# Activation loads on Pool's queue, the first scaling to bf16 on Pool, and a setup without a block of its own

**Profile.** One profiled execution on the slowest core, in us unless ns is written; L12 is line 12 of the kernel. 1 busy time (PEld: TensorE's weight loads), 2 busy tenths in 40 slices (PEclk: granted clock), 3 DMA queues, 4 the chain that ended last, 5 costly groups with the idle time before them and its releaser, 6 DMA issues.

```text
span 3457.0 us, 58392 instructions; the slowest of 8 cores (3433.0 to 3457.0 us)
## 1 busy us (share of the span) xinstructions
PE 3123.4 (90%) x18298; PEld 1537.1 (44%) x18298; DVE 1621.1 (47%) x2422; ACT 1464.9 (42%) x2671; POOL 789.9 (23%) x1353
## 2 busy tenths in 40 slices
PE   0669999999999999999999999999999999999985
PEld 0224545444454544445454544445444444445443
DVE  1435454544545445444545455453554445454432
ACT  0525345263524536263434526253443626355241
POOL 2433122131222112131212212121221213122131
PEclk9989999999999999999999999999999999999997
DMA  9999963755546374654546363544637475464957
GB/s 116 142 151 180 177 196 96 198 152 152 154 132 186 90 202 109 186 158 132 169 131 189 93 198 118 180 149 126 185 102 207 104 184 131 145 173 102 246 184 223
DMA packets 191047, 539.80 MB, mean 156 GB/s; under 512 B 22680, under 2 KB 61152, under 8 KB 190752
## 3 DMA queue, kind: packets, MB, share of 16 engines
q1 hardware_dynamic: 133072, 466.47, 48.8%
q0 software_dynamic: 56368, 68.78, 10.7%
q10 hardware_dynamic: 1312, 0.81, 0.1%
HBM read 519.67 MB, written 68.24 MB: 170 GB/s over the span
## 4 chain that ended last, share of the span: by engine, by line
PE 61%; DMA 13%; DVE 6%; issue 6%; POOL 5%; ACT 4%; another core or an unknown queue 1%; SPq 1%; DVEq 0%; ACTq 0%; POOLq 0%
PE psF L611 18%; PE psF L627 17%; PE psM L764 7%; PE psM L645 6%; DMA fw<-wsc 4%; DMA X<-x_prompt 3%; PE psM L657 3%; DMA y_prompt<-X 3%; PE psM L695 3%; PE psO L723 2%; PE psM L594 1%; PE psM L699 1%; DVE tmp L1076 1%; DMA wsc<-w_up 1%
## 5 line engine op out<-in xcount | busy, mean ns | idle before, releaser
L611 PE MATMUL psF<-ffnT,fw 128*128 128x512 bf16 (+1 forms) x5984 | 1349.6, 377 | 79.5 <-DMA fw<-wsc 70.7
L611 PEld LDWEIGHTS psF<-ffnT,fw 128*128 128x128 bf16 x5984 | 566.1, 100 | 725.8 <-issue 125.6
L627 PE MATMUL psF<-fw,hT 128*128 128x512 bf16 (+1 forms) x2860 | 656.1, 380 | 6.3 <-DMA fw<-wsc 5.1
L645 PE MATMUL psM<-actT,mw 128*128 128x512 bf16 (+1 forms) x2176 | 498.5, 374 | 4.8 <-ACT gbuf L836 3.1
L627 PEld LDWEIGHTS psF<-fw,hT 128*128 128x128 bf16 (+1 forms) x2860 | 276.4, 98 | 325.6 <-issue 15.1
L805 ACT ACTIVATE scr<-psF 128x512 f32<-128x512 f32 (+1 forms) x374 | 213.5, 571 | 424.0 <-PE psF L611 421.9
L1006 DVE SCALAR_TENSOR_TENSOR hT<-scr,psF 128x512 bf16<-128x512 f32 (+1 forms) x374 | 246.9, 660 | 268.6 <-PE psF L611 237.3
L1002 DVE SCALAR_TENSOR_TENSOR scr<-scr,psF 128x512 f32<-128x512 f32 (+1 forms) x374 | 245.0, 655 | 209.6 <-ACT scr L805 209.3
L645 PEld LDWEIGHTS psM<-actT,mw 128*128 128x128 bf16 x2176 | 208.8, 99 | 259.7 <-issue 25.0
L921 ACT ACTIVATE pT<-psM 128x512 bf16<-128x512 f32 x464 | 252.4, 595 | 164.3 <-PE psM L699 150.6
L1193 POOL TENSOR_SCALAR st<-st 128x1 f32<-128x1 f32 (+1 forms) x195 | 53.1, 272 | 1106.3 <-ACT xsb L954 398.2
(11 more groups left out here) (145 smaller groups left out, 3277.6 us busy)
## 6 DMA issues: line engine op xcount, KB each, us to landing
fw<-wsc SPq DMA_DIRECT2D x544, 512.0 KB, 5.6
mw<-wsc SPq DMA_DIRECT2D x248, 512.0 KB, 5.4
X<-x_prompt SPq DMA_DIRECT2D x64, 512.0 KB, 8.9
y_prompt<-X POOLq DMA_DIRECT2D x64, 512.0 KB, 7.6
fw<-wsc SPq DMA_DIRECT2D x34, 256.0 KB, 5.9
wsc<-w_in POOLq DMA_DIRECT2D x12, 512.0 KB, 46.6
wsc<-w_gate POOLq DMA_DIRECT2D x11, 512.0 KB, 37.7
wsc<-w_up POOLq DMA_DIRECT2D x11, 512.0 KB, 35.7
```

The source lines that it names most:

```text
L611: i = pe.matmul(psF[t][:, TS], lhsT=wv[:, f % 2, k, :], rhs=ffnT[:, k, TS], start=(k == 0), stop=(k == 7))
L627: i = pe.matmul(psF[t][0:nr, :], lhsT=hT[:, kf, b * 128:b * 128 + nr], rhs=wv[:, kf % 4, :], start=(kf == 0), stop=(kf == NF - 1))
L645: i = pe.matmul(psM[t][:, TS], lhsT=wv[:, m % 2, k, :], rhs=actT[:, k, TS], start=(k == 0), stop=(k == 7))
```

**Timings so far.**

| What | Value |
|---|---|
| median of 3 runs | 3454.35 us |
| the profiled execution, its own time | 3458.6 us |
| its span, slowest core (1) | 3457.0 us |
| spans of the eight cores | 3433.0 to 3457.0 us |
| PE busy | 3123.4 us (90%) |
| DVE busy | 1621.1 us (47%) |
| ACT busy | 1464.9 us (42%) |
| POOL busy | 789.9 us (23%) |
| granted TensorE clock, mean, core 1 | 0.974 |
| VectorE's scaling to bf16, L1025, 128x1024, 130 of them | 753 ns each |
| load of X, issue to landing | 8.9 us |
| store of y_prompt, issue to landing | 7.6 us |

**Reference program.**

```
xn = rms_norm(x, norm_mix)
u, g, q, k, v = split(xn @ w_in)                 # 5 x 512 columns
uc = causal_conv(u);  h = rg_lru(uc)             # recurrence with gates from uc
y_lru = gelu(g) * h
y_att = attend(q, k, v)                          # own chunk of 64 and 8 before it
x = x + concat(rms_norm(y_lru), rms_norm(y_att)) @ w_out
xn = rms_norm(x, norm_ffn)
x = x + (silu(xn @ w_gate) * (xn @ w_up)) @ w_down
y = rms_norm(x, norm_final)
```

**Modification.** X of tiles 2 and later is loaded from Pool's queue, and X of tile 1 half a turn earlier on SyncE's; the scaling of the new tile to bf16 is done by Pool right behind the factor; the setup's instructions are moved to the head of each engine's main program, with no block end between; the gate weights are copied before slot 18; the two conversions of the k weights come last; in a slot with attention the v and o steps go first; the first `ssl` step of a prompt tile is in slot 33, not 31.

```diff
-def casts_of():
+def casts_of(late_k):
...
-    order += gu[:16] + [("k", 0), ("k", 1)]
-    return order + gu[16:] + [("dn", half, i) for half in range(2) for i in range(6)]
+    ks, dn = [("k", 0), ("k", 1)], [("dn", half, i) for half in range(2) for i in range(6)]
+    return order + (gu + dn + ks if late_k else gu[:16] + ks + gu[16:] + dn)
...
         put(10 + b, "sq1", b)
-        put(11 + b, "xs1", b)
         put(13 + b, "t1", b)
...
-        for i in range(len(rounds_of(T, NS))):
-            put(34 + i, "att", i)
...
-        put(l + (31, 39)[pr], "ssl", pr)
+        put(l + (33 if prompt else 31, 39)[pr], "ssl", pr)
...
+    if prompt:
+        for i in range(len(rounds_of(T, NS))):
+            first = [step for step in plan[34 + i] if step[0] in ("v", "o")]
+            plan[34 + i] = first + [("att", i)] + [step for step in plan[34 + i] if step[0] not in ("v", "o")]
...
-    order += [(xload_at[p, b] if p >= 1 else 0, -1, b, ("x", p, b)) for p, b in xload_at if p]
+    order += [(xload_at[1, b] - NSLOTS // 2, -1, b, ("x", b)) for b in range(tiles[1]["nb"])]
...
-            block = es1.enter_context(nc.Block())
...
+        def setup_gpsimd(g):
...
+            g.wait_ge(u_half, 15)
...
-                v.wait_ge(u_misc, 16 * 4)
-                v.tensor_copy(out=gw[:], in_=gst[:])
...
         def _(pe):
+            pe.wait_ge(d_ident, 1)
...
-                            transposes(("t1", p, a[0]), d_xs1, BLK[p] + a[0] + 1, T["nr"])
+                            transposes(("t1", p, a[0]), g_xs1, BLK[p] + a[0] + 1, T["nr"])
...
         def _(v):
+            setup_vector(v)
...
+                    if (p, s) == (0, 18):
+                        v.wait_ge(u_misc, 16 * 4)
+                        v.tensor_copy(out=gw[:], in_=gst[:])
...
-                        if kind == "xs1":
-                            scale(("t1", p, x[0]), R1, g_r1, BLK[p] + x[0] + 1, d_xs1, p % 2, T["nr"], x[0])
...
+            def load_x(p, T, b):
+                g.wait_ge(s_y[b], 16 * (p - 1))
+                r0 = T["row0"] + b * 128
+                g.dma_start(out=X[0:T["nr"], p % 2, b, :], in_=(xp if T["kind"] == "p" else xs)[r0:r0 + T["nr"], :]
+                            ).then_inc(s_x[b], 16)
...
+                    if 2 <= p < J and 5 <= s < 5 + tiles[p]["nb"]:
+                        load_x(p, tiles[p], s - 5)
...
                             rsqrt(T["nr"], SS1 + x[0], T1C + x[0], R1 + x[0], a_sq1, BLK[p] + x[0] + 1, g_t1, g_r1)
+                            g.wait_ge(g_r1, BLK[p] + x[0] + 1)
+                            g.tensor_scalar(out=xsb[0:T["nr"], xturn["t1", p, x[0]] % 2, :], in0=X[0:T["nr"], p % 2, x[0], :],
+                                            scalar1=st[0:T["nr"], R1 + x[0]:R1 + x[0] + 1], scalar2=None,
+                                            op0=ALU.mult).then_inc(g_xs1, 1)
...
-                    p, b = x
-                    T = tiles[p]
-                    if p >= 2:
-                        sp.wait_ge(s_y[b], 16 * (p - 1))
-                    r0 = T["row0"] + b * 128
-                    sp.dma_start(out=X[0:T["nr"], p % 2, b, :], in_=(xp if T["kind"] == "p" else xs)[r0:r0 + T["nr"], :]
-                                 ).then_inc(s_x[b], 16)
+                    b, r0 = x[0], tiles[1]["row0"] + x[0] * 128
+                    sp.dma_start(out=X[:, 1, b, :], in_=xp[r0:r0 + 128, :]).then_inc(s_x1[b], 16)
```

More of the change, by code:

```diff
@@ L286, in build @@
     xorder = list(xturn)
-    casts = casts_of()
+    casts = casts_of(SEQ >= 1536)
     cast_no = {key: i for i, key in enumerate(casts)}
@@ L354, in build @@
         EP05 = cst[:, 41:42]
-        s_x = [sem("x%d" % b) for b in range(4)]
-        s_ext, s_bias, s_gfin, g_mask = sem("ext"), sem("bias"), sem("gfin"), sem("g_mask")
+        s_x0, s_x1, s_x = ([sem("x%s%d" % (n, b)) for b in range(4)] for n in ("first", "second", ""))
+        s_ext, s_bias, s_gfin, g_mask, d_ident = sem("ext"), sem("bias"), sem("gfin"), sem("g_mask"), sem("d_ident")
         s_cast = [sem("cast%d" % i) for i in range(NCAST)]
@@ new lines, in build @@
+        gst = ya[:, 0:2, :].rearrange("p a (j c) -> p a j c", j=4)
+        identf, turnf = scr[:, 0, 0:128], scr[:, 0, 128:256]
+        rows, cols = scr[0:64, 0, 256:384], scr[0:64, 0, 384:512]
+        E8 = scr[0:8, 1, :]
+        u_rows, u_misc, u_e8, u_cols, u_cst, u_gains = (sem("u_" + n) for n in ("rows", "misc", "e8", "cols", "cst", "gains"))
+        u_clr, u_gst, u_id, u_half, u_lam, u_ext = (sem("u_" + n) for n in ("clr", "gst", "id", "half", "lam", "ext"))
+        vectors = [(conv_w.rearrange("j (c p) -> (j c) p", p=128), 0)]
@@ new lines, in build, with setup_sync @@
+        vectors += [(w.rearrange("(c p) -> c p", p=128), r) for w, r in
+                    [(conv_b, 16), (lru_ba, 20), (lru_bx, 24), (lru_lambda, 28),
+                     (norm_mix, 32), (norm_ffn, 40), (norm_lru_out, 48), (norm_attn_out, 52)]]
+        def setup_sync(sp):
+            for w, r in vectors[5:]:
+                if r == 32:
+                    sp.wait_ge(u_clr, 1)
+                sp.dma_start(out=rows[r:r + w.shape[0], :], in_=w).then_inc(u_rows, 16)
+            for b in range(4):
+                sp.dma_start(out=X[:, 0, b, :], in_=xp[b * 128:(b + 1) * 128, :]).then_inc(s_x0[b], 16)
+            sp.wait_ge(u_ext, 2)
+            sp.dma_start(out=ext, in_=E8[:, 0:400]).then_inc(s_ext, 16)
@@ new lines, in setup_gpsimd @@
+        def setup_gpsimd(g):
+            for n in range(4):
+                cast(g, n)
+            g.memset(gst[:], 0.0).then_inc(u_gst, 1)
+            g.memset(scr[:, 0, 0:256], 0.0).then_inc(u_id, 1)
+            g.wait_ge(u_id, 1)
+            g.affine_select(out=identf[:], in_=identf[:], pattern=[[-1, 128]], compare_op=ALU.not_equal, fill=1.0,
+                            base=0, channel_multiplier=1).then_inc(u_id, 1)
+            g.affine_select(out=turnf[:], in_=turnf[:], pattern=[[1, 128]], compare_op=ALU.not_equal, fill=1.0,
+                            base=-127, channel_multiplier=1).then_inc(u_id, 1)
+            g.memset(cst[:, 40:41], -0.5).then_inc(u_half, 1)
+            g.memset(cst[:, 41:42], 0.5).then_inc(u_half, 1)
+            for n in range(4, NCAST):
+                cast(g, n)
+            g.memset(ones[:], 1.0).then_inc(u_half, 1)
+            for blk in range(8):
+                g.memset(vext[:, blk, :, 64:65], 1.0).then_inc(u_half, 1)
+            g.memset(pT0[:], 0.0).then_inc(u_half, 1)
+            g.memset(hprev[:], 0.0).then_inc(u_half, 1)
+            g.memset(upre[:, :, 0:3], 0.0).then_inc(u_half, 1)
+            g.memset(biasN[:], NEG).then_inc(u_half, 1)
+            g.memset(qT[:], 0.0).then_inc(u_half, 1)
+            g.wait_ge(u_half, 15)
@@ new lines, in setup_vector @@
+        def setup_vector(v):
+            v.memset(scr[32:64, 0, 256:384], 0.0).then_inc(u_clr, 1)
+            v.memset(rowsT[:], 0.0)
+            v.memset(tails[:], 0.0)
+            v.memset(E8[:, 257:400], 0.0).then_inc(u_ext, 1)
+            v.wait_ge(u_e8, 16)
+            v.tensor_scalar(out=E8[:, 0:257], in0=E8[:, 0:257], scalar1=E8[:, 256:257], scalar2=8.0, op0=ALU.subtract,
+                            op1=ALU.mult).then_inc(u_ext, 1)
+            v.wait_ge(u_rows, 16 * len(vectors))
+            v.transpose(out=cols, in_=rows).then_inc(u_cols, 1)
+            v.wait_ge(u_cols, 1)
+            for q in range(4):
+                ch = slice(32 * q, 32 * q + 32)
+                v.tensor_copy(out=gains[ch, :, :].rearrange("p g k -> p (g k)"), in_=cols[32:64, 32 * q:32 * q + 24]
+                              ).then_inc(u_gains, 1)
+                v.tensor_copy(out=cst[ch, 0:20], in_=cols[0:32, 32 * q:32 * q + 20])
+                v.tensor_scalar(out=cst[ch, 20:28], in0=cols[0:32, 32 * q + 20:32 * q + 28], scalar1=0.5, scalar2=None,
+                                op0=ALU.mult)
+                v.tensor_copy(out=cst[ch, 44:48], in_=cols[0:32, 32 * q + 28:32 * q + 32]).then_inc(u_cst, 1)
+            v.wait_ge(u_id, 3)
+            v.tensor_copy(out=ident[:], in_=identf[:]).then_inc(d_ident, 1)
+            v.tensor_copy(out=turned[:], in_=turnf[:])
+            v.wait_ge(u_lam, 2)
+            v.tensor_scalar(out=cst[:, 28:32], in0=cst[:, 44:48], scalar1=-8.0, scalar2=None, op0=ALU.mult)
+            v.tensor_scalar(out=cst[:, 32:36], in0=cst[:, 44:48], scalar1=-4.0, scalar2=None, op0=ALU.mult)
@@ new lines, in setup_scalar @@
+        def setup_scalar(a):
+            a.dma_start(out=E8[:, 0:257], in_=rel_bias).then_inc(u_e8, 16)
+            for w, r in vectors[:5]:
+                a.dma_start(out=rows[r:r + w.shape[0], :], in_=w).then_inc(u_rows, 16)
+            a.wait_ge(u_gst, 1)
+            for g, w in enumerate([lru_wa, lru_wx]):
+                for hf in range(2):
+                    a.dma_start(out=gst[hf * 64:(hf + 1) * 64, g, :, hf * 64:(hf + 1) * 64],
+                                in_=w.rearrange("(j h) i o -> h i j o", h=2)[hf]).then_inc(u_misc, 16)
```

(22 more changed lines are left out.)

**Effect.** The kernel now needs 1.2% more time.

The kernel became slower by 1.24%: ratio 1.0124, 95% interval 1.0104 to 1.0144; 3490.7 and 3492.1 us against 3448.2 and 3454.4. The forecast was 3395 us, range 3345 to 3445. Runs in which a die of the chip (four of its eight cores) was at a lower granted clock than in the others are left out of every comparison, or only the four cores of the other, undisturbed die are compared.

What follows compares the result with a forecast made beforehand. TensorE was taken to bound the kernel, at 90% of the span: 3454 less 45 (startup) less 80 (turns' waits) plus 65 to 110 (Pool's scaling) gave 3394 to 3439 us; forecast 3395, 8 in 10 between 3345 and 3445.

Steps and rivals of the forecast that it cites:

- TensorE bounds the kernel, and only its waits can change: Whole kernel: TensorE is busy 90% of the span, so time can only come out of its waits.
- Pool's scaling takes 3.0 to 3.7 us, and TensorE loses 80 to 110 us to it: Every later turn: scaling 1,024 columns takes 3.0 to 3.7 us on Pool, 0.75 on VectorE; transposes wait, costing 80 to 110.
- X loaded by Pool's queue lands about when it did: Loads of X in the turns: landing time about unchanged, since the stores still gate it; no cost counted.
- The turns' old waits give about 80 us back: Later turns: 42.4 us of waits for fw and most of 32.1 us for squares' sums go; about 80 over sixteen tiles.
- the two terms: Later turns: about 80 us gained from old waits, against 80 to 110 us lost to Pool's scaling.
- Startup gives 45 us, perhaps more: Kernel's head: one block removes the setup wait, ScalarE held 76.5 us; only 45 counted as DMA is near 100% busy.
- The step from the sum to the forecast: Whole kernel: from a sum of 3394 to 3439 us it took 3395, as startup may give more than 45.
- Feared: each turn loses 12 us and 3530 us result: Slow case: Pool's scaling over 4.5 us, each turn loses 12 us net, startup gives nothing: 3530 us; slower by over 2% 0.05.

**Why the prediction was wrong.**

The main cause of the slowdown is the scaling on Pool. On the same four cores of one chip the kernel before took 3403 us, the change with the scaling put back on VectorE 3383, and the change with it on Pool (and one order of startup loads altered, which moved the startup by 3 us) 3465: 82 us for the scaling. Moved alone into the old kernel, it costs 68 us there. By the slowest core, and across two chips, the figure is 101 us: 3378 us with the scaling on VectorE, in a single run, where the kernel before takes 3436, against 1.24% more than the kernel before with it on Pool. Without the scaling on Pool the change would have been a small gain, 20 to 33 us on the mean of the cores.

- **TensorE bounds the kernel, and only its waits can change: held.** Its busy time is 3130 us after and 3123 before. The net change of its waits between 400 and 3200 us, 23 us, is about that of the fourteen turns, 28.
- **Pool's scaling takes 3.0 to 3.7 us, and TensorE loses 80 to 110 us to it: nearly held.** It takes 2.85 us. The waits for the scaled blocks rose by 97 us, from 14.3 to 110.9 on the mean of the cores, but with the scaling on VectorE and all else changed they are 35.8, so 75 us of the 97 are the scaling's. The four blocks follow one another on Pool every 4.0 us, where TensorE wants one every 2.3 to 2.5.
- **X loaded by Pool's queue lands about when it did: this step failed.** Its first block landed 23.2 us after the turn's begin instead of 20.5: it was issued 0.8 us later and took 9.5 us instead of 7.7. Each transpose waits for square, factor and scaling of its block, so this came back as waits for the scaled blocks: 21.5 us (35.8 against 14.3) with the scaling on VectorE, and 22 us when the queue of X alone was switched. The term was put at nothing because the stores still gate the loads; they do, but not they alone.
- **The turns' old waits give about 80 us back: the waits went, but not all of the time.** The waits for feed-forward weights fell from 39.3 to 1.1 us and those for the sums of squares from 32.1 to 0, together 70 us over fourteen turns; less the 21.5 of the step before, 49 are left. The turn became 2.0 us longer, 28 us over the fourteen. That lies in the 0 to 30 that the two terms made as they were derived (80 to 110 less 80). The sum itself had 65 in the place of 80, for which no reason was given.
- **Startup gives 45 us, perhaps more: this step failed.** It gave 9.5 (the third turn begins at 423.4 us instead of 432.9). The wait at the end of the setup block did go, and the first transpose came at 27.5 us instead of 97.8; but TensorE then stood 48 us at one place for the v weights. Taking that wait away by another order of the loads made the startup only 3 us shorter on the four cores that can be compared. The DMA engines are busy 90% in the first 100 us before and about all the time to 300 us in both kernels, so the conversions' rate is the likely limit; fewer or smaller conversions were not tried, so that is argued and not shown. The estimate had no row under it, and the row it named against itself, DMA near 100%, was the one to go by.
- **The step from the sum to the forecast failed too.** The sum was 3394 to 3439 us, and the forecast took its lower end because the startup might give more. With 9.5 instead of 45 the sum would have been 3429 to 3475, and with 80 in place of the 65 3445 to 3475.
- **What the sum left out is the slowest core.** The mean of the cores rose by 22 us (3444.6 to 3466.4), the slowest by 32 in the profiles and about 40 in the times. Cores 2 and 3 waited 129 and 120 us for the scaled blocks, the others 101 to 111: for five turns core 2's turns took 4 to 5 us more than the other cores'. In those turns X's first block landed 27 to 28 us after the turn's begin and TensorE waited 8 to 9 us at that block's transposes; in the turns behind it landed at 22 to 25 and the wait was 3 to 5. The longer scaling is not needed for this: with it on VectorE, the turns of one core in which X landed at 26 to 28 us were 5 to 7 us longer than those behind. With X on SyncE's queue the first block landed at 24 us or earlier in every profiled turn, before the change and in two other kernels. Why it lands late on some cores is open.
- **Feared: each turn loses 12 us and 3530 us result.** Neither was seen; the turn lost 2.0. The two didn't belong together either: 12 us net in each of fourteen turns is 168 us, which makes 3622.

One reserve stands against these prices. On the two other chips the cores of the kernel before come out at one of two levels some 60 us apart. Its profile has all eight cores at 3433 to 3457 us, within 24 us of each other, so how much its waits are at the lower level no trace shows. On the mean of the cores the change without Pool's scaling gained 20 to 33 us, less than the 49 of waits and 9.5 of startup.

A wait costs more than its own length when the clock falls in it: in one turn of core 1 it fell to 0.50 and the next eight matmuls took 3.62 us instead of about 1.8. Before and after have 12 and 11, and 11 and 9 of such groups in fourteen turns of two cores, so it doesn't explain the loss; with the scaling on VectorE there are 4 and none, and that, some 20 us (the feed-forward matmul's mean is 380 ns instead of 384, over about 5,000 of them between 400 and 3200 us), is part of what the scaling on Pool threw away.

**What to carry to other kernels.**

Price an operation that is moved to another engine at the rate of its chain: square, factor and scaling of a block, times the blocks, against the pace at which the bounding engine wants them; here 4.0 us against 2.4. Then price what starts the chain: a load that lands 2.7 us later at its head delays everything behind it. A change can take away 70 us of waits and still lose when its parts add 97, so price the parts apart and build them apart. An idle stretch at the head, even one of 70 us, is worth only what the next limit leaves of it: look at who else is busy there.

**What the runs showed of the hardware.**

- Pool's scaling of f32 to bf16 with one factor per partition took 1.572 us for 512 columns and 2.850 for 1,024, so 2.5 ns a column and 0.29 us beside; VectorE took 0.753 us for 1,024. In all executions of one profile the 1,024 columns took 2.845 to 2.855 us. Another scaling on Pool from f32 to bf16, the one that the prediction went by, took 1.88 us on the mean for 512 columns and up to 2.47, so the rate is not that of every such operation. The Trainium skill, page "GPSIMD Engine Reference", section "4.1 Engine selection", sends elementwise work to VectorE but calls one-input operations on GpSimd roughly line-rate; the trace does not agree with the latter, it has a factor of 3.8, and the measurement decides.
- A load of X (512 KB) by Pool's queue took 9.5 us to land for the first block of a turn, and 7.7 us by SyncE's queue in the kernel before; with Pool's queue the first block landed later than 25 us after the turn's begin in some turns of some cores, with SyncE's in none.
- Two waits that stand in the same slots cover each other: with Pool's scaling alone in the old kernel the wait for feed-forward weights was 10.0 us on the mean of cores 0 to 3, where the kernel before had 40.1 on the same.
- Eight cores with the same work differ by 40 us after the change (3449.3 to 3489.2). In the profile of the kernel in which Pool scaled half the columns the spans of the cores go from 3378 to 3453 us, and nearly in step with them X's first block lands from 22.6 to 26.8 us after the turn's begin. Pairs of cores of the kernel before change between two levels from one run to the next; the cause of that is open.
